# The softmax's division moved behind the product with the values

### What is the reference?

```python
for qs in range(0, seq, Q_BLOCK):            # Q_BLOCK = 128
    ke = qs + Q_BLOCK
    s = jnp.einsum('bqhd,bkhd->bhqk', q[:, qs:ke], k[:, :ke]) * scale
    s = jnp.where(mask, s, jnp.finfo(jnp.float32).min)
    p = jax.nn.softmax(s, axis=-1).astype(v.dtype)
    outs.append(jnp.einsum('bhqk,bkhd->bqhd', p, v[:, :ke]))
o = jnp.concatenate(outs, axis=1).reshape(bsz, seq, MLA_WIDTH)
return o @ w_attn_proj
```

### What does the change do?

The probabilities stay undivided when they are turned and multiplied with the values. The product has its operands swapped, so that queries stand on the output partitions; ACT multiplies each head's 64 columns with the reciprocal of the row sum while it copies them to a new tile `o_norm`; PE transposes this tile in two pieces of 128 columns back into PSUM, from where `o_out` copies it as before. On ACT and PE the new steps are put at fixed places in the order.

```diff
-        probs_ready = of_layer("probs_ready", 16)
+        o_normed = of_layer("o_normed", 4)
+        o_turned = of_layer("o_turned", 4)
...
+        o_norm = at(22016, SEQ)
...
-                def shares(c):
-                    w = P * (CASES[c][1] + 1)
+                def o_scale(c):
+
                     lo = 16 * (c % 2)
+                    act.wait_ge(o_psum, upto(l, o_psum, c + 1))
                     act.wait_ge(row_sum_inverted, upto(l, row_sum_inverted, c + 1))
                     for hh in range(4):
-                        act.activation(probs[:, c % 2, hh, 0:w], probs[:, c % 2, hh, 0:w], ACT.Copy,
-                                       scale=norm[:, 2, lo + 8 + hh:lo + 9 + hh]).then_inc(probs_ready, 1)
+                        last = act.activation(o_norm[:, hh * VD:(hh + 1) * VD], bank(2, SEQ + hh * VD, SEQ + (hh + 1) * VD), ACT.Copy,
+                                              scale=norm[:, 2, lo + 8 + hh:lo + 9 + hh])
+                    last.then_inc(o_normed, 1)
...
                 def o_out(c):
                     hg, qb = CASES[c]
-                    act.wait_ge(o_psum, upto(l, o_psum, c + 1))
+                    act.wait_ge(o_turned, upto(l, o_turned, c + 1))
...
                 exps(0)
                 gate(5)
-                shares(0)
                 gelu_square(2)
                 exps(1)
                 probsT_out(0)
-                shares(1)
                 gate(6)
-                o_out(0)
+                o_scale(0)
                 gelu(2)
                 exps(2)
+                o_out(0)
                 probsT_out(1)
-                shares(2)
                 gate(7)
+                o_scale(1)
+                exps(3)
                 o_out(1)
-                exps(3)
                 probsT_out(2)
-                shares(3)
+                o_scale(2)
                 o_out(2)
                 probsT_out(3)
                 gelu_square(3)
                 gelu(3)
+                o_scale(3)
                 o_out(3)
...
                     for hh in heads:
-                        pe.wait_ge(probs_ready, upto(l, probs_ready, 4 * c + hh + 1))
+                        pe.wait_ge(probs_exp, upto(l, probs_exp, 4 * c + hh + 1))
...
                     for hh in range(4):
-                        lo = hh % 2 * VD
                         for k in range(qb + 1):
-                            last = mm(psum[lo:lo + VD, 2, SEQ + hh // 2 * P:SEQ + (hh // 2 + 1) * P], vtok[:, k, hg * 4 + hh, :],
-                                      probsT[:, hh, k, :], start=k == 0, stop=k == qb)
+                            last = mm(bank(2, SEQ + hh * VD, SEQ + (hh + 1) * VD), probsT[:, hh, k, :], vtok[:, k, hg * 4 + hh, :],
+                                      start=k == 0, stop=k == qb)
                     last.then_inc(o_psum, 1)
+
+                def o_turn(c):
+
+                    pe.wait_ge(o_normed, upto(l, o_normed, c + 1))
+                    for i in range(2):
+                        last = pe.transpose(bank(2, SEQ + i * P, SEQ + (i + 1) * P), o_norm[:, i * P:(i + 1) * P], ident[:, :])
+                    last.then_inc(o_turned, 1)
...
                 values(0, 3)
                 scores(2)
+                o_turn(0)
                 probs_turn(1)
                 gate(7)
                 values(1, 3)
                 scores(3)
+                o_turn(1)
                 pe.wait_ge(gates_sbuf, upto(l, gates_sbuf, 8))
                 attn_proj(0, 4)
...
                 values(2, 3)
                 probs_turn(3, (0, 1))
+                o_turn(2)
                 outputs(3, 3)
                 probs_turn(3, (2, 3))
...
                 values(3, 4)
                 glu_piece(1, 1, 6, 1, (0, 1, 2))
+                o_turn(3)
```

More of the change, by code:

```diff
@@ L312, in build @@
         norm = sb("norm", [P, 8, 32])
-        ARENA = 22016
+        ARENA = 22272
         arena = sb("arena", [P, ARENA])
```

### What does the profiler show before the change?

One profiled execution on the slowest core, in us unless ns is written; L12 is line 12 of the kernel. 1 busy time (PEld: TensorE's weight loads), 2 busy tenths in 40 slices (PEclk: granted clock), 3 DMA queues, 4 the chain that ended last, 5 costly groups with the idle time before them and its releaser, 6 DMA issues.

```text
span 942.2 us, 10294 instructions
## 1 busy us (share of the span) xinstructions
PE 788.4 (84%) x4060; PEld 394.0 (42%) x4060; DVE 407.4 (43%) x928; ACT 178.3 (19%) x439; POOL 37.5 (4%) x96
## 2 busy tenths in 40 slices
PE   6995989999999976677689989899998997687566
PEld 5643445444454432233256444454445452233222
DVE  4979997713252110011039899892316111111001
ACT  3131434420111100011021233452002110010001
POOL 3100000300100000000020000000001000000000
PEclk9997999999999987897799999999999998988898
DMA  9830422089679999999993233023994999999993
GB/s 265 264 138 0 179 89 90 1 312 405 248 297 409 409 409 410 409 409 408 352 372 127 90 135 117 19 87 146 399 390 168 396 408 409 409 409 409 410 409 144
DMA packets 94227, 258.04 MB, mean 274 GB/s; under 512 B 22416, under 2 KB 24544, under 8 KB 93664
## 3 DMA queue, kind: packets, MB, share of 16 engines
q1 hardware_dynamic: 92864, 257.28, 71.1%
q10 hardware_dynamic: 1312, 0.06, 0.1%
HBM read 256.27 MB, written 1.05 MB: 273 GB/s over the span
## 4 chain that ended last, share of the span: by engine, by line
PE 43%; SPq 26%; DVE 17%; DMA 6%; issue 5%; PEldq 2%; ACT 1%; PEld 1%; DVEq 0%
SPq L554 17%; PE psum L1591 16%; PE psum L1942 6%; DMA arena<-in_w_exp_up 6%; SPq L588 5%; PE psum L2007 4%; SPq L573 3%; PE psum L1835 3%; PE psum L1996 2%; DVE arena L1266 2%; PE psum L2022 2%; PE psum L2031 2%; PE psum L1656 2%; DVE arena L1285 1%; PE psum L1743 1%
## 5 line engine op out<-in xcount | busy, mean ns | idle before, releaser
L1591 PE MATMUL psum<-ringA,hT 128*128 128x512 f32 (+1 forms) x384 | 150.8, 549 | 0.8 <-issue 0.8
L2007 PE MATMUL psum<-ringA,arena 128*32 128x512 f32 x640 | 89.3, 709 | 54.0 <-DMA ringA<-in_w_exp_up 52.7
L1508 DVE SCALAR_TENSOR_TENSOR arena<-arena,psum 128x256 f32<-128x256 f32 x16 | 6.7, 421 | 227.9 <-ACT arena L989 227.9
L1591 PEld LDWEIGHTS psum<-ringA,hT 128*128 128x128 f32 x384 | 69.1, 191 | 76.9 <-issue 76.9
L2007 PE MATMUL psum<-arena 128*32 128x512 f32 x384 | 54.9, 722 | 33.7 <-DMA arena<-in_w_exp_up 31.4
L1591 PE MATMUL psum<-ringA,arena 128*128 128x512 f32 (+1 forms) x176 | 74.2, 579 | 2.0 <-ACT arena L814 1.1
L2007 PEld LDWEIGHTS psum<-ringA,arena 128*32 128x32 f32 x640 | 25.1, 127 | 116.7 <-issue 116.7
L1996 PEld LDWEIGHTS psum<-arena 128*128 128x128 f32 x512 | 58.4, 192 | 20.8 <-issue 20.8
L1996 PE MATMUL psum<-arena 128*128 128x128 f32 x512 | 61.0, 277 | 6.8 <-issue 4.1
L2031 PE MATMUL psum<-arena 128*128 128x512 f32 x128 | 57.7, 594 | 1.9 <-DVE arena L1520 1.9
L1942 PE MATMUL psum<-ringA,hT 128*128 128x512 f32 x128 | 56.8, 596 | 1.7 <-ACT hT L966 1.2
(11 more groups left out here) (249 smaller groups left out, 923.3 us busy)
## 6 DMA issues: line engine op xcount, KB each, us to landing
ringA<-in_w_exp_gate SPq DMA_DIRECT2D x20, 2048.0 KB, 20.9
ringA<-in_w_exp_up SPq DMA_DIRECT2D x20, 2048.0 KB, 23.6
ringB<-in_w_exp_down SPq DMA_DIRECT2D x14, 2048.0 KB, 23.5
ringA<-in_w_in SPq DMA_DIRECT2D x24, 1024.0 KB, 8.1
arena<-in_w_exp_gate SPq DMA_DIRECT2D x12, 2048.0 KB, 23.7
arena<-in_w_exp_up SPq DMA_DIRECT2D x12, 2048.0 KB, 23.8
arena<-in_w_exp_down SPq DMA_DIRECT2D x6, 2048.0 KB, 23.8
ringA<-in_w_glu SPq DMA_DIRECT2D x8, 1024.0 KB, 8.7
```

Source lines behind the costliest of these rows:

```text
L1591: last = mm(dst, lhs(c), rhs(c), start=c == 0, stop=c == n - 1, **kw)
L2007: last = mm(psum[e * SLOT:(e + 1) * SLOT, par, :], gathered[:, c0 + c, e * SLOT:(e + 1) * SLOT], unit[:, e, :, c, :], start=c0 + c == 0, s ...
```

### How long did it take before?

| | before |
|---|---|
| median of 3 runs | 946.97 us (944.19 to 947.08) |
| the profiled execution's own time | 943.98 us |
| its span in the profile | 942.2 us |
| PE busy | 788.4 us (84%) |
| DVE busy | 407.4 us (43%) |
| ACT busy | 178.3 us (19%) |
| DMA | 258.04 MB, mean 274 GB/s |
| mean granted clock of PE | 0.942 |

### What did the forecast say?

The prediction took the matrix engine (PE) to bound the stage. Per layer 2.3 + 0.9 + 2.8 + 1.5 - 0.5 = 7.0 us, 14 us for two layers, against 947 us unchanged: 961 us, range 954 to 966.

### Faster or slower?

New time over old: 1.0173, so slower.

The changed kernel takes 960.29 us (median of 4 runs, 960.23 to 963.83), the kernel before 946.68 us beside it: 13.6 us slower by the medians. The ratio of the runs is given as 1.0173, with a 95% interval of 1.0152 to 1.0194, which would be 16.4 us (14.4 to 18.4); the quotient of the two medians is 1.0144.

A forecast was written before the change was run, and what follows sets the result against it.

The forecast's parts named there:

- PE sets the pace of the stage, and what ACT saves is worth nothing: Stage where the change acts, both layers: PE almost alone bounds it; the ACT pass removed lies off the path.
- The probabilities' first transposes: First turn of the probabilities on PE: it alone waited for ACT's division; dropping that wait saves 0.5 us a layer.
- The swapped product: Values product on PE with 128x128 loads, 119 ns a step: 5.7 us instead of 3.4, +2.3 us a layer.
- Eight transposes of the output: New turns of the output on PE, eight a layer at 110 ns each: +0.9 us a layer.
- The first attention projection starts 3.5 us late in each layer: PE waits for the second output's copy behind the last case's exponentials: 3.5 us late, 0.7 added work, 2.8 idle.
- The third output's scaling, turn and copy: Ahead of the next state-space output product: ACT scales four slices at about 0.3 us, then the copy; 1.5 us a layer.
- The delay passes to the end: After the stage: expert weights start streaming when it frees their space, so the 14 us delay should reach the end.
- the stream of expert weights takes up none of it: Strongest opposing case: already queued expert-weight transfers absorb the delay and time stays at 947 us; within 0.3% had chance 0.04.

### Why was the prediction right?

The forecast was 961 us with a range of 954 to 966; the time is 960.29 us, 13.6 us above the 946.68 us of the kernel before (the ratio of the runs, 1.0173 with an interval of 1.0152 to 1.0194, would put it at 14.4 to 18.4 us).

The main cause: with the division behind the product, PE, which ran this stage almost without gaps before, waits for ACT twice in a layer and has more work. The stage runs from the third state-space output product to the second attention projection, and it grew from 59.8 us to 66.0 in layer 1 and 67.6 in layer 0. Of the 6.16 us that a layer's stage is longer without any clock effect, 2.11 go with the output copy that was put behind four exponentials on ACT (with the copy alone moved back ahead of them the stage took 63.84 us instead of 65.95), 1.45 with the turn and the copy of the third output (covered with other PE work: 62.39), and 2.60 remain, of which 1.56 are the swapped product (alone in the kernel before: 61.35 against 59.79). The other 1.04 us are, by the rows, four turns of 0.22 to 0.24 us, the copy's own 0.56 us ahead of the projection and 0.23 more in that projection (7.10 us for 6.87), less 0.44 us of a wait for the division that is gone and 0.2 us by which the products' net cost is smaller here than in the run with the swap alone. These sizes are those of the rows, and the run times follow them only roughly: with the copy moved back the kernel took 949.3 us, 8.9 less against the kernel before where the rows of both layers gave 5.9, and the swap alone, 3.1 us in the rows, added 0.9.

- *PE sets the pace of the stage, and what ACT saves is worth nothing.* Right. ACT's busy time fell from 178.3 to 175.1 us and the kernel got slower.
- *The probabilities' first transposes (four, of the first case) stop waiting for the division, 0.5 us a layer.* Right: they take 0.44 us where they took 0.88.
- *The swapped product costs 2.3 us a layer, by the step of other products with 128x128 loads (119 ns).* The step is 109 ns, the sum 2.0, and 0.4 of that comes back in the pieces behind it: 1.56 us in the kernel before with the swap alone. The term was too large by 0.7. (The steps it gave for the kernel before, 67 to 80 ns, are 67 to 82: 8 in 0.66 us.) A load of 128 columns takes 192 ns in the rows where one of 64 takes 137. The Trainium skill, "TensorE: Matmul & The Clock Gate", section "LDWEIGHTS (loading the stationary operand)", has the load's cost go by its columns, 1.2 of them per ns, which would be 53 ns more for 64 columns more. With that difference the trace agrees, at 55 ns; the loads themselves are longer here than the 107 and 53 ns of the rule. Two heads of 64 partitions each stepped at 67 ns a product before, one head on all 128 steps at 109 now. The Trainium skill says on the same page, in "Part 3: Packing small matmuls", that products whose outputs lie in different column groups run side by side. A step of 67 ns with 128 moving columns, where products of 128 columns on all output partitions step at 119, agrees with that; no run took the two heads apart, so it is not shown.
- *Eight transposes of the output, two for each of four cases, 0.9 us a layer.* A pair takes 0.22 us in the chain, 0.45 where PE was idle before it: three at 0.22 and one at 0.45 are 1.1 us. Right but for that one.
- *The first attention projection starts 3.5 us late in each layer, 2.8 of it idle, because the copy stands behind the exponentials.* Right in its mechanism: it starts 3.07 us late in layer 1 (35.84 us after the stage's start, for 32.77), and 2.70 are idle. The added work ahead of it is 0.4 us and not 0.7. Put alone into the kernel before, the late copy opens gaps of 2.92 and 2.91 us. Behind such a gap, or the short one of 0.56 us, the projection itself takes 0.2 us more at full clock (7.11 for 6.87), which the sum did not have.
- *The third output's scaling, turn and copy cost 1.5 us.* The next state-space product starts 2.01 us after the values product instead of 0.59: 1.42 us. But 0.45 of it is the turn, which the sum counts among the transposes; PE is idle for 0.58 and 0.57 us, 1.15 in all. The term was too large by 0.35, mostly since ACT's four slices took 0.94 us and not the 1.2 of the estimate.
- *The delay passes to the end, and the stream of expert weights takes up none of it.* Right in these two profiles: from layer 0's stage to layer 1's the kernels take 397.7 and 398.1 us, and from layer 1's to the end 282.3 and 282.9. It is not shown for every kernel: with the late copy alone in the kernel before the stages grew by 12.4 us and the run time by 9.5.

What the sum did not have is the clock. The terms gave 7.0 us a layer, 14 in all, and the stages measured 6.16 and 12.3 without it; in the profile 1.7 us more came from a projection that ran at a lower clock after its gap in layer 0 (8.80 us for 7.11). So part of the agreement is luck: the oversized terms and the missing clock stand against each other, and the forecast of 961 us is closer to 960.29 than its terms are to the rows. The late copy alone, in the kernel before, shows how large that term can be: the granted clock fell to 0.5 in both layers and the projection took 10.1 us in place of 6.87. With the gap filled with products whose result is not used it took 7.1, and the kernel's loss went from 9.5 to 6.5 us, though the intervals of these two overlap. The Trainium skill, "TensorE: Matmul & The Clock Gate", section "Part 1: The HAM clock gate", has these two levels, 1.2 and 2.4 GHz, with the lower one as the state of an engine that was idle. The trace agrees: 0.51 behind the gap and 1.00 where the gap was filled. It does not fall behind each gap of that size: in layer 1 of the changed kernel it stayed at 1.00 behind 2.70 us.

### What carries over to other kernels?

Less arithmetic on an engine with slack is worth nothing when it adds a round trip (PE to ACT to PE to ACT) to the engine that sets the pace; count the hand-overs first and then look for work to put between them. When a copy that PE waits for moves down in the written order of another engine, it waits for everything that now stands ahead of it, including what that waits for in its turn. A gap of a few microseconds on PE can cost its own length again in the work behind it (2.91 us idle, then a projection of 10.18 us in place of 7.10), so price a gap with the clock.

### What did the runs show of the hardware?

- A gap of 2.9 us on PE brought the granted clock to 0.5 in both layers of one profile, and one of 2.7 us lowered it in one layer of two (0.91 and 0.75 in the two windows of 5 us). Six product instructions in the gap (2.74 us) kept it at 1.00 in all four cases. The projection behind it took 10.1, 8.8 and 7.1 us.
- Whether the clock falls differs between executions of the same piece. At the start of this stage PE had waited 1.7 us for DVE in thirteen of the sixteen layers profiled. In three of these the granted clock then was 0.53 to 0.58 and the first product took 3.24 to 3.51 us; in the other ten it took 1.93.
- A float32 product with 128x128 loads and 64 moving columns steps at 109 ns, one with 128x64 loads and 128 columns, two heads on the two halves of the output partitions, at 67 ns, for the same arithmetic.
- A scaled copy of 64 columns from PSUM costs ACT 0.23 us of its time (0.93 for four).
